# Mixer and MLP alternation set by debt in microseconds, with smaller first groups, chained weight loads and earlier key loads

### Which function is being tuned?

```python
for l in range(2):
    h = rms_norm(x, attn_norm[l])
    # h @ w_in -> 2816 columns: sliding-window attention (window 128, sinks)
    # and an HGRN2 recurrence (state 128 x 128 per head, chunks of 32), side by side
    mix, nk, nv, ns = mixer(h, k_bufs[l], v_bufs[l], states[l], ...)
    x = x + mix @ w_o[l]                                # 1024 x 1024
    h = rms_norm(x, mlp_norm[l])
    u = square(relu(h @ w_up[l]))                       # 1024 x 4096
    x = x + u @ w_down[l]                               # 4096 x 1024
return rms_norm(x, final_norm), new keys, new values, new states
```

### Which lines change?

The loop now steps the mixer first. Each mixer step adds `rate[0]` us to a debt, and the MLP runs blocks until the debt is paid: a block yields its own estimated matmul time, 1.4 us for an up block of 384 tokens (less for fewer), 0.9 us for a down block, 0.5 us for a step of its prologue. The rate depends on the kind of tile. The groups become nine, the first ones of 2, 3 and 5 tiles. `load_w_in` waits on POOL for the load two before it to land; at the start the constants go first and the MLP weight loads wait for the projection's. The cached keys of an S tile are loaded with its `x`, into `X[3]` and no longer into `ft` after the fence. Some steps are moved: the two transposes of `out_proj` change places, the product `qeTs` follows `atm`, and a K tile has one more yield.

```diff
+    def wait_for(self, e, keys):
+        for r in keys:
+            if r in self.last_write:
+                self._wait(e, self.last_write[r])
...
         def load_w_in(l, order=range(6)):
-            for gi in order:
+            order = list(order)
+            for n_, gi in enumerate(order):
                 c0, c1 = WGRP[gi]
+                if n_ >= 2:
+                    P.wait_for('pool', ['w_in_g%d' % order[n_ - 2]])
                 P.op('pool', lambda e: e.dma_start(out=w_in_sb[:, :, c0:c1], ...
...
+        P.wait_for('pool', ['w_in_g4'])
         load_w_o(0)
+        P.wait_for('pool', ['w_in_g5'])
         load_wu(0, 0, 0)
         load_wd(0, 0, 0)
+        P.wait_for('pool', ['w_o1'])
         load_wu(0, 1, 1)
         load_wd(0, 1, 1)
...
-            kcsA = ft[:, 0:1024].bitcast(BF16).rearrange("p (j d) -> p j d", j=NSMP)
+            kcsA = X[3][:].bitcast(BF16).rearrange("p (j d) -> p j d", j=NSMP)
...
             fence(FTS, SK)
-            P.op('pool', lambda e: e.dma_start(out=kcsA, in_=ck[sl].rearrange("j k d -> k j d")), writes=['kcsA'], dma='l_kc')
...
-        for n in (4, 6, 6, 6, 6, 5, 6, 6):
+        for n in (2, 3, 5, 6, 6, 6, 5, 6, 6):
...
             if t['smp']:
+                P.op('pool', lambda e: e.dma_start(out=X[3][:].bitcast(BF16)..., in_=ck[t['sl']].rearrange("j k d -> k j d")), writes=['X3'], dma='l_kc')
...
+        RATE = {0: 0.62, 1: 0.6, 3: 0.8, 4: 0.45}
+        RATE_K, RATE_S, RATE_F = 0.85, 1.8, 1.8
+        rate = [0.0]
...
+                rate[0] = RATE_K if t['kind'] == 'K' else RATE_S if t['smp'] else RATE[4 if t['part'] == 3 and t['i'] > 5 else t['part']]
...
+                if alone and not t['smp']:
+                    rate[0] = RATE_S
...
                                 ups[iu]()
                                 iu += 1
+                                us = 1.4 * ntok / 384
                             else:
                                 downs[idn]()
                                 idn += 1
+                                us = 0.9
...
-                            yield
+                            yield us
...
-        acc = 0.0
+        debt = 0.0
...
         while m_on or l_on:
             moved = False
-            if l_on:
+            if m_on:
                 try:
-                    r = next(gl_)
-                    if r != BLOCKED:
-                        moved = True
-                        acc += RATIO
+                    r = next(gm)
+                    if r == BLOCKED:
+                        debt = max(debt, 0.1)
                     else:
-                        acc = max(acc, 1.0)
+                        moved = True
+                        debt += rate[0]
                 except StopIteration:
-                    l_on = False
...
+                    m_on = False
             if not m_on:
-                acc = 0.0
+                debt = 1.0
+            while debt > 0 and l_on:
+                try:
+                    r = next(gl_)
+                    if r == BLOCKED:
+                        debt = 0.0
+                        break
+                    moved = True
+                    debt -= r
+                except StopIteration:
+                    l_on = False
```

More of the change, by code:

```diff
@@ L23 @@
 NPASS = 8
-MIX_RATE = 1.1
 class Prog:
@@ L271, in build_program @@
         P.op('sp', lambda e: e.dma_start(out=X[0][:], in_=x_a[0:128, :]), writes=['X0'], dma='lX0')
+        P.op('pool', lambda e: e.dma_start(out=identb[:], in_=c_identb), writes=['identb'], dma='cb0')
+        P.op('pool', lambda e: e.memset(dmy, 0.0), writes=['dmy'])
+        P.op('pool', lambda e: e.memset(EPS_AP[:], EPS), writes=['eps_ap'])
+        P.op('pool', lambda e: e.dma_start(out=negm[:], in_=c_negm), writes=['negm'], dma='cb1')
+        P.op('pool', lambda e: e.dma_start(out=ma[:], in_=c_ma.rearrange("a p n -> p a n")), writes=['ma'], dma='cb9')
+        for i in range(3):
+            P.op('pool', lambda e: e.memset(vaug[i][:], 1.0), writes=['vaug%d' % i])
+        for l in range(2):
+            P.op('pool', lambda e: e.memset(S[l][:], 0.0), writes=['S%d' % l])
         load_w_in(0)
+        gstage = ft[0:48, 1024:1152]
+        P.op('sp', lambda e: e.dma_start(out=gstage, in_=gains), writes=[QH], dma='c19')
         cl_list = [(identf, c_identf), (coss, c_coss), (sins, c_sins),
@@ L288, in build_program @@
         P.op('sp', lambda e: e.dma_start(out=mkd[:], in_=c_mkd.rearrange("a p n -> p a n")), writes=['mkd'], dma='c21')
[L289 to L292, removed]
         P.op('sp', lambda e: e.dma_start(out=esink[:].rearrange("p l h -> p (l h)"), in_=sinks.rearrange("l h -> (l h)").unsqueeze(0).partition_broadcast(128)), writes=['esink'], dma='c11')
-        gstage = ft[0:48, 1024:1152]
         lbr = ft[:, 0:1024].rearrange("p (l c) -> p l c", l=2)
         P.op('sp', lambda e: e.dma_start(out=ft[:, 0:1024], in_=lbraw.rearrange("l c -> (l c)").unsqueeze(0).partition_broadcast(128)), writes=[QA, E1], dma='c12')
-        P.op('sp', lambda e: e.dma_start(out=gstage, in_=gains), writes=[QH], dma='c19')
         P.op('sp', lambda e: e.dma_start(out=fing[:], in_=fin_g.partition_broadcast(128)), writes=['fing'], dma='c10')
@@ L305, in build_program @@
         P.op('dve', lambda e: e.tensor_copy(out=gT[:], in_=FB[0][:, 0:48]), reads=['FB0'], writes=['gT'])
[L306 to L311, removed]
         for i, b in enumerate(BB):
             P.op('dve', lambda e: e.memset(b[:], 0.0), writes=[BK[i]])
+        P.wait_for('pool', ['w_in_g4'])
         load_w_o(0)
+        P.wait_for('pool', ['w_in_g5'])
         load_wu(0, 0, 0)
         load_wd(0, 0, 0)
+        P.wait_for('pool', ['w_o1'])
         load_wu(0, 1, 1)
         load_wd(0, 1, 1)
+        for i, (t, d) in enumerate([(mc0, c_mc0), (mns, c_mns)]):
+            P.op('pool', lambda e: e.dma_start(out=t[:], in_=d), writes=[t.name], dma='cb%d' % (i + 2))
         mA, mB = role[:, 0:1], role[:, 1:2]
@@ L513, in out_proj @@
             xt, xkey = X[t['xs']], 'X%d' % t['xs']
+            tr_bf(BB[1], BK[1], [mix[:, i * 128:(i + 1) * 128] for i in range(4, 8)], ['mixh'])
+            P.op('dve', lambda e: e.tensor_copy(out=mixT[:, 4:8, :].rearrange("p k t -> p (k t)"), in_=bfv(BB[1])[:, 0:512]), reads=[BK[1]], writes=['tq1'])
+            yield 1
             tr_bf(BB[0], BK[0], [mix[:, i * 128:(i + 1) * 128] for i in range(4)], ['mixa'])
@@ L516, in out_proj @@
             yield 1
-            tr_bf(BB[1], BK[1], [mix[:, i * 128:(i + 1) * 128] for i in range(4, 8)], ['mixh'])
-            P.op('dve', lambda e: e.tensor_copy(out=mixT[:, 4:8, :].rearrange("p k t -> p (k t)"), in_=bfv(BB[1])[:, 0:512]), reads=[BK[1]], writes=['tq1'])
             yield 1
@@ L553, in B_tile @@
             yield 1
-            P.op('dve', lambda e: e.tensor_tensor(out=qeTs.rearrange("p h (c t) -> p h c t", c=4), in0=qeT.rearrange("p h (c t) -> p h c t", c=4),
-                                                  in1=bc(bgc[:, :, 9:13], 3, [128, 4, 4, 32]), op=ALU.mult), reads=['tq0', bgk], writes=['tq1'])
+            yield 1
             def fa(e):
@@ L564, in B_tile @@
                  reads=[BK[0], 'ma'], writes=['atm'])
+            P.op('dve', lambda e: e.tensor_tensor(out=qeTs.rearrange("p h (c t) -> p h c t", c=4), in0=qeT.rearrange("p h (c t) -> p h c t", c=4),
+                                                  in1=bc(bgc[:, :, 9:13], 3, [128, 4, 4, 32]), op=ALU.mult), reads=['tq0', bgk], writes=['tq1'])
             yield 1
@@ L634, in B_sample @@
             qeTm = [Sp[:, :, i * 64:(i + 1) * 64] for i in range(2)]
-            SK = ['sst0', 'sst1', 'sst2', 'sbf0', 'sbf1', 'kcsA', 'vcs0', 'vcs1', 'qeTm0', 'qeTm1']
+            SK = ['sst0', 'sst1', 'sst2', 'sbf0', 'sbf1', 'vcs0', 'vcs1', 'qeTm0', 'qeTm1']
             tr_bf(BB[0], BK[0], [qe[:, h, :] for h in range(4)], ['qe'])
@@ L677, in B_sample @@
                 bank, bkey = fb()
-                tr_bf(bank, bkey, [kcsA[:, j, :]], ['kcsA'])
+                tr_bf(bank, bkey, [kcsA[:, j, :]], ['X3'])
                 P.op('act', lambda e: e.activation(out=kcT[q_], in_=bfv(bank)[:, 0:128], func=AF.Copy), reads=[bkey], writes=[KCT[q_]])
@@ L722, in B_sample @@
                 yield 1
+            want_x(t['k'] + 1)
             hg_norm(par)
@@ L774, in K_tile @@
             P.op('act', lambda e: e.activation(out=fgp, in_=fgp, func=AF.Ln), reads=[FGp], writes=[FGp])
+            yield
             yield
@@ L864, in load_x @@
             if t['smp']:
+                P.op('pool', lambda e: e.dma_start(out=X[3][:].bitcast(BF16).rearrange("p (j d) -> p j d", j=NSMP), in_=ck[t['sl']].rearrange("j k d -> k j d")), writes=['X3'], dma='l_kc')
                 P.op('dve', lambda e: e.memset(xt[64:128, :], 0.0), writes=[xkey])
@@ L915, in Fg @@
                 yield from start_F(k)
-                want_x(k + 1)
+                if not tiles[k]['smp']:
+                    want_x(k + 1)
                 yield from F_tile(tiles[k])
@@ L925, in switch_o @@
```

(25 more changed lines are left out.)

### What does the profiler show before the change?

One profiled execution on the slowest core, in us unless ns is written; L12 is line 12 of the kernel. 1 busy time (PEld: TensorE's weight loads), 2 busy tenths in 40 slices (PEclk: granted clock), 3 DMA queues, 4 the chain that ended last, 5 costly groups with the idle time before them and its releaser, 6 DMA issues.

```text
span 3564.2 us, 51202 instructions; the slowest of 8 cores (3539.2 to 3564.2 us)
## 1 busy us (share of the span) xinstructions
PE 2760.1 (77%) x15737; PEld 1508.4 (42%) x15737; DVE 1491.6 (42%) x3110; ACT 1333.9 (37%) x3212; POOL 957.2 (27%) x1462
## 2 busy tenths in 40 slices
PE   3679978999799543878868897588876668895498
PEld 1345544555455322444434443344443334453254
DVE  1234443545444333344434453344443324444455
ACT  2444444344444212433334333343354434342312
POOL 3223322322222200323312332133343333331010
PEclk8789988999999865989979998799887779998599
DMA  9104541434334586233432367433430213346354
GB/s 160 51 36 81 98 119 36 76 67 102 88 72 86 95 159 142 37 71 66 84 109 54 66 101 154 123 78 77 90 101 24 77 48 66 66 85 124 109 83 92
DMA packets 210697, 307.81 MB, mean 86 GB/s; under 512 B 24848, under 2 KB 144832, under 8 KB 210368
## 3 DMA queue, kind: packets, MB, share of 16 engines
q0 software_dynamic: 137712, 160.19, 29.7%
q1 hardware_dynamic: 72720, 144.36, 12.1%
HBM read 402.95 MB, written 65.80 MB: 132 GB/s over the span
## 4 chain that ended last, share of the span: by engine, by line
PE 58%; DMA 14%; ACT 8%; DVE 6%; issue 6%; POOL 5%; SPq 0%; another core or an unknown queue 0%; DVEq 0%; ACTq 0%; POOLq 0%
PE UB L1081 15%; PE DB L1099 14%; PE FB L364 12%; PE BB L526 5%; DMA xp<-X 3%; DMA X<-x 3%; DMA xacc<-xp 3%; PE FB L348 2%; PE BB L560 2%; DMA ft<-st_in 2%; DMA ft<-ck 2%; DVE KC L551 1%; PE BB L600 1%; PE BB L599 1%; DMA w_in_sb<-w_in 1%
## 5 line engine op out<-in xcount | busy, mean ns | idle before, releaser
L1081 PE MATMUL UB<-hTm,wu 128*128 128x384 bf16 (+2 forms) x4096 | 740.5, 327 | 44.9 <-ACT rl L1084 22.4
L1099 PE MATMUL DB<-wd,uT 128*128 128x512 bf16 x2880 | 762.4, 391 | 5.8 <-DVE xacc L1102 4.5
L1102 DVE SCALAR_TENSOR_TENSOR xacc<-DB,rr,xacc 128x512 f32<-128x512 f32 x720 | 536.8, 747 | 282.5 <-PE DB L1099 243.7
L364 PE MATMUL FB<-w_in_sb,hT 128*128 128x512 bf16 (+1 forms) x2504 | 581.9, 377 | 20.7 <-DVE hT L351 6.7
L1084 ACT ACTIVATE rl<-UB 128x384 bf16<-128x384 f32 (+2 forms) x512 | 236.2, 461 | 805.5 <-PE UB L1081 720.0
L1081 PEld LDWEIGHTS UB<-hTm,wu 128*128 128x128 bf16 x4096 | 400.1, 102 | 296.8 <-issue 105.6
L1085 DVE TENSOR_TENSOR uT<-rl 128x384 bf16<-128x384 bf16 (+2 forms) x512 | 226.2, 442 | 673.5 <-ACT rl L1084 659.8
L1099 PEld LDWEIGHTS DB<-wd,uT 128*128 128x128 bf16 x2880 | 274.5, 101 | 269.1 <-issue 48.4
L364 PEld LDWEIGHTS FB<-w_in_sb,hT 128*128 128x128 bf16 x2504 | 248.5, 101 | 286.6 <-issue 66.2
L526 PE MATMUL BB<-w_o_sb,tq 128*128 128x512 bf16 x720 | 200.7, 425 | 42.9 <-DVE tq L518 39.4
L374 POOL TENSOR_TENSOR ft<-ft 128x512 f32<-128x512 f32 x90 | 113.9, 1266 | 434.2 <-ACT ft L373 434.2
(11 more groups left out here) (205 smaller groups left out, 3599.4 us busy)
## 6 DMA issues: line engine op xcount, KB each, us to landing
wu<-w_up POOLq DMA_DIRECT2D x128, 512.0 KB, 7.4
wd<-w_dn POOLq DMA_DIRECT2D x128, 512.0 KB, 7.1
X<-x SPq DMA_DIRECT2D x53, 512.0 KB, 4.7
xp<-X SPq DMA_DIRECT2D x45, 512.0 KB, 4.0
xacc<-xp SPq DMA_DIRECT2D x43, 512.0 KB, 4.1
x<-xacc SPq DMA_DIRECT2D x32, 512.0 KB, 3.4
w_in_sb<-w_in POOLq DMA_DIRECT2D x15, 1024.0 KB, 36.5
X<-x_a SPq DMA_DIRECT2D x21, 512.0 KB, 4.3
```

Source lines behind the costliest of these rows:

```text
L364: ins = e.matmul(bank[:, 0:c1 - c0], lhsT=hT[:, kc, :], rhs=w_in_sb[:, kc, c0:c1], start=(kc == 0), stop=(kc == 7))
L1081: ins = e.matmul(UB[:, 0:ntok], lhsT=wu[:, kc, fc * 128:(fc + 1) * 128], rhs=hTm[:, kc, c0:c0 + ntok], start=(kc == 0), stop=(kc == 7))
L1099: ins = e.matmul(DB[di][0:np_, :], lhsT=uT[pui][:, fc, off:off + np_], rhs=wd[:, fc, half * 512:(half + 1) * 512], start=(fc == 0), stop=( ...
L1102: P.op('dve', lambda e: e.scalar_tensor_tensor(out=xacc[0:np_, s_, half * 512:(half + 1) * 512], in0=DB[di][0:np_, :], scalar=rr2[0:np_, s ...
```

### How fast was the old version?

| | |
|---|---|
| time, median of three runs | 3571.38 us |
| profiled execution, its own time | 3565.28 us |
| its span in the profile, slowest core | 3564.2 us |
| PE busy | 2760.1 us (77%) |
| DVE, ACT, POOL busy | 1491.6, 1333.9, 957.2 us |
| mean granted clock, all cores | 0.873 to 0.875 of full speed |

### Did it help?

Faster: a run takes 3.1% less time than it did.

The changed kernel takes 0.9694 of the time before (95% interval 0.9611 to 0.9778): 3.1% faster, about 109 us of 3567 us. The times behind the ratio are 3446.02, 3465.45 and 3469.18 us after, 3567.28 and 3571.38 us before. The profiled execution took 3469.18 us, with a span of 3468.1 us. Some executions on this chip run at a lower clock on one die; ratios and times given here leave them out, and where the profiled execution was one of them, it is read from the cores of the other die.

A forecast was written before the change was run, and what follows sets the result against it. The prediction took TensorE to bound the kernel wherever both streams have work. Gains of 80, 50, 40, 30 and 40 us summed to 240 us, giving 3330 us, 8 times in 10 between 3200 and 3470.

The forecast's parts named there:

- TensorE bounds where both streams have work: Near 801 us TensorE is busy 86.1 of 90 us; five slices without MLP work lose about 264 us of full-clock matmul time.
- 80 us back at the first S tile: Around the first S tile: MLP work kept in hand fills TensorE beside the mixer, 80 us back.
- the MLP emptied its queue and had nothing for the S tiles: Kernel before: an MLP block went with 1.1 mixer steps, so the MLP kept up and had no work left there.
- about seven were foretold: At the first S tile: some seven tiles in hand, as a part 0 tile pays 19 us of the 29 needed.
- The MLP that the stage's steps pay for: First S tile: its 60-odd steps at 1.8 bring about 110 us of MLP.
- At the last S tile 50 were foretold: Last S tile: 50 us back where the mixer ran without MLP work beside it.
- 40 us at the start of part 3: Start of part 3: 40 us back, with little MLP work left in hand there.
- 40 us from chained loads and small groups at the start: Start: first projection weights land in about 20 us, not 42.8, and small groups start the MLP earlier; 40 us together.
- 30 us from fewer waits of the MLP for a fresh tile: MLP: fewer short waits for a tile the mixer has just finished, 30 us back.
- The strongest case against it: Ninth group streams MLP weights again; POOL's chained waits delay TensorE; backlog unused: 3680 us. Slower by over 2%: 0.05.

### Why was the prediction right in direction and wrong in size?

**The main cause.** The gain is that of two parts together: the loop that pays for MLP blocks by estimated time, and the moved steps of the mixer, which put MLP blocks between an operation and the matmul that needs it and, being more steps, also pay for more MLP. With these two alone the kernel before went to 0.966 of its time, as far as the whole change (0.969) or further. The loop alone gave 0.990, and all the rest of the change under the old loop nothing (3587 us, before 3558 to 3576). What the moved steps do by themselves is open. The forecast was 3330 us, 240 us less; 109 us came, and 3446 to 3469 us lie at the upper end of its range.

**Right: TensorE bounds where both streams have work, and the loss is idle time and low clock.** Busy time hardly changed (2760 to 2729 us on the page). In the first S tile it rose from 43% of 171 us at clock 0.67 to 71% of 193 us at 0.86. The Trainium skill, "TensorE: Matmul & The Clock Gate", section "HAM oscillation — how this bites in real kernels", tells that waits in which TensorE idles lower the clock of the matmuls behind them. By that page a wait that is filled gives back clock as well as time, and the S stages of this trace agree.

**Wrong premise, and a term too large: 80 us back at the first S tile.** The prediction held that before "the MLP emptied its queue and had nothing for the S tiles". When the mixer reached the first S tile before, 21 tiles were stored and the MLP had done 15 (its down blocks load 64 weights a tile: 960 loads, core 1). It then did one more and stood at 16. It had work in hand but not in reach: the next group held the S tile, and a group starts its second chunk only when that chunk's tiles are stored. The changed kernel came with 792 loads, 12.4 tiles, so 8.6 were in hand where about seven were foretold, and did 3.6 in the stage, to 16 again. The down blocks of the MLP in that stage, before and after (stretch, PE busy, PEld busy, clock, DMA, GB/s):

```profile
1225.00:1396.00 171.00, 19.63 (x64) 5.92 (x64) 0.67 0.76 147
```

```profile
1177.00:1370.00 193.00, 61.70 (x232) 20.59 (x232) 0.86 0.86 163
```

The MLP that the stage's steps pay for was foretold nearly right: 110 us at 29 us a tile are 3.8 tiles. But 1.0 was there before, and the stage grew by 22 us. TensorE stood 21.9 us at the fence behind the chained loads, a wait that the prediction foresaw and took nothing off the 80 for. Busy time times clock rose by 69 us, and 47 us less were lost. At the last S tile 50 were foretold and 41 came. The MLP stopped at the end of a group, but that the group's end caps the gain is not shown: with the loop alone the MLP went from 10.6 to 14.1 tiles in that stage, as much work with no boundary in the way.

**Wrong: 40 us at the start of part 3.** Over part 3, 7 us more were lost. The MLP waits for a group of six tiles that the mixer has only begun. In 210 us before and 230 us after it ran the first pass of one chunk, 32 up matmuls (windows of the tile UB; PE, PEld and ACT busy, clock, DMA, GB/s), with no down matmul before and 8 after:

```profile
2690.00:2900.00 210.00, 7.15 (x32) 3.29 (x32) 1.96 (x4) 0.77 0.18 53
```

```profile
2600.00:2830.00 230.00, 7.87 (x32) 3.59 (x32) 1.97 (x4) 0.75 0.22 71
```

The backlog did not reach here, since the next group wasn't whole; smaller groups there were not tried.

**Wrong: 40 us from chained loads and small groups at the start.** The first load did land in 17.4 us and not 42.8, but the first tile was stored at 134 us instead of 109. The step that failed is that an earlier load means an earlier tile: POOL waits for the next loads and can't compute the rotary meanwhile, which held TensorE 29.9 us. Without the waits the first tile was stored at 106 us and the kernel took 0.963 of the time before. With the old groups it took 0.964. The rest of part 0 won 21 us, which doesn't make up for the 27 lost; how much of the 21 is the groups' is not known.

**Wrong: 30 us from fewer waits of the MLP for a fresh tile.** TensorE's waits behind the load of a stored tile into `xacc` rose from 158.3 to 181.8 us (core 1); the changed kernel has one more group, and whether that is the reason was not tested.

**Missed: the K stage.** The prediction gave it nothing, and it is the largest term, 59 us: 44 while the K tiles run (143 us lost before, 99 after) and 15 in the first tile of part 3 (24 and 9). With the loop alone the K tiles already lost only 108 us, though TensorE waited 53.0 us there for their logarithm, more than the 42.7 before. But the first tile of part 3 then lost 91 us, because the MLP output that it needs was stored 10 us after the last K tile. With the moved steps that row was ready 149 us early, the logarithm's waits fell to 10.5 us, and the losses were 98 and 8 us. So the prediction left out two things: among the K tiles the paid MLP fills time (35 of the 44 us came with the loop alone), and at their end the MLP must be ahead. The wait for the logarithm is the small part.

**The strongest case against it** named POOL held by the chained waits. It was real: 28 us at the start, which came back when the waits were left out. The 22 us in the first S tile did not, since a wait of 31.2 us for the cached values took their place.

### What carries over to other kernels?

Where two streams of work share in-order queues, ask of each low stretch whether the second stream has work in reach: tiles in hand behind a group that must be whole are none. Weigh busy time by granted clock and cut both traces at the same events of the work, else work put off looks like time won. A wait for a transfer put on an engine that also computes passes to every engine that needs its results. And where each step pays for work of the other stream, a step that is moved or added can both hide a wait and shift the balance; run it against a changed rate before you say which of the two it was.

### What did the runs show of the hardware?

In the profiled execution after, cores 6 and 7 ran the stretch from 430 to 550 us at a granted clock of 0.80 and 0.79, with TensorE busy 114 and 116 of 120 us; the other six cores had 0.97 to 0.99 at 110 to 112 us. They did 704 and 706 weight loads in it, the others 796 to 804. These two cores ended last, at 3468.1 and 3464.7 us, the others at 3414.9 to 3449.6 us. In windows of 10 us core 6 had 0.81 in ten of the twelve, with TensorE busy 9.0 to 9.9 us in each, where core 1 had 1.00 in eleven of its twelve. A steady 0.81 is neither of the two levels of 1.2 and 2.4 GHz. So a low clock is not always the trace of idle time before it; no run here shows its cause.

With all projection loads queued at once the first took 42.8 us to land, two in flight at a time 17.4 us, while the cores moved about the same: 142 GB/s over the first 110 us in both. Chaining changed the order in which data came and not how fast.
